# A new opening stage and a new order of the expert gathers in a hybrid decoder trunk

**Profiler page.** How to read it: one execution, slowest core, us unless ns; L and a number is a source line. 1 busy time by engine, 2 the same in 40 slices (tenths; PEclk the granted TensorE clock), 3 DMA queues, 4 the chain that set the end, 5 groups by cost and what they waited for, 6 DMA issues and landing times. The chain is left out here.

```text
span 3440.2 us, 29515 instructions
## 1 busy us (share of the span) xinstructions
PE 2175.2 (63%) x10056; PEld 1189.3 (35%) x10056; DVE 2065.7 (60%) x4390; ACT 403.1 (12%) x753; POOL 2162.0 (63%) x2117
## 2 busy tenths in 40 slices
PE   4858002687756788698837787799774730471077
PEld 3847001445641166334621176333561100110011
DVE  6863999614979177604889077512779459308900
ACT  2234001101100031211100021111110000000000
POOL 2564246676647765577557755367566777777775
PEclk8979555899879998698879998599787975796599
DMA  8657379899999999999999999689999999999999
GB/s 339 230 189 294 138 249 382 336 416 385 375 415 356 395 383 419 349 419 419 406 382 347 412 382 419 252 350 395 355 412 329 391 419 420 420 420 420 420 419 366
DMA packets 347310, 1257.64 MB, mean 366 GB/s; under 512 B 38416, under 2 KB 40592, under 8 KB 347168
## 3 DMA queue, kind: packets, MB, share of 16 engines
q0 software_dynamic: 294912, 1073.87, 78.7%
q1 hardware_dynamic: 45920, 158.87, 11.8%
q10 hardware_dynamic: 6336, 23.07, 1.9%
HBM read 1253.56 MB, written 2.10 MB: 365 GB/s over the span
## 5 line engine op out<-in xcount | busy, mean ns | idle before, releaser
L1550 POOL DMA_INDIRECT ring<-in_u,idx x1024 | 967.3, 945 | 665.0 <-DVE dots L858 425.4
L858 DVE CUSTOM_DVE_ANT_0 ring<-ring,h_now 128x1024 f32<-128x1024 f32 x976 | 1160.3, 1217 | 295.2 <-DMA ring<-in_u,idx 287.5
L1550 POOL DMA_INDIRECT ring<-in_v,idx_by_k x1024 | 1011.5, 988 | 408.0 <-issue 248.2
L336 PE MATMUL acc<-ring,spread 128*32 128x512 f32 x4096 | 934.0, 611 | 505.1 <-DMA ring<-in_v,idx_by_k 502.3
L336 PEld LDWEIGHTS acc<-ring,spread 128*32 128x32 f32 x4096 | 218.1, 110 | 1124.2 <-issue 1113.0
L422 PE MATMUL bank<-hT,wring 128*128 128x256 f32 x2048 | 461.1, 388 | 12.4 <-ACT tmp L1353 12.4
L422 PEld LDWEIGHTS bank<-hT,wring 128*128 128x128 f32 x2048 | 396.5, 195 | 79.7 <-issue 23.7
L1181 DVE TENSOR_REDUCE f_nm<-bank 128x1 f32<-128x128 f32 (+3 forms) x64 | 31.3, 491 | 324.9 <-PE bank L652 324.8
L1563 POOL TENSOR_TENSOR ring<-ring,htok 128x1024 f32<-128x1024 f32 x48 | 133.4, 2793 | 125.3 <-DMA ring<-in_mt 125.2
L858 DVE CUSTOM_DVE_ANT_0 ring<-ring,htok 128x1024 f32<-128x1024 f32 x48 | 57.4, 1226 | 248.5 <-DMA ring<-in_u,idx 248.1
L1353 ACT ACTIVATE tmp<-bank 128x256 f32<-128x256 f32 (+3 forms) x212 | 90.5, 436 | 507.6 <-PE bank L422 364.0
(11 more groups left out here) (159 smaller groups left out, 2214.3 us busy)
## 6 DMA issues: line engine op xcount, KB each, us to landing
wring<-in_wt SPq DMA_DIRECT2D x224, 512.0 KB, 6.6
ring<-in_mt SPq DMA_DIRECT2D x68, 512.0 KB, 9.0
ring<-in_mt ACTq DMA_DIRECT2D x44, 512.0 KB, 5.1
ring<-in_u,idx POOLq DMA_INDIRECT x1024, 10.9
ring<-in_v,idx_by_k POOLq DMA_INDIRECT x1024, 7.5
xT<-in_xt SPq DMA_DIRECT2D x1, 2048.0 KB, 8.3
out_xt<-xT SPq DMA_DIRECT2D x2, 1024.0 KB, 10.1
htok<-in_crow SPq DMA_DIRECT2D x1, 512.0 KB, 9.1
```

Source lines behind the costliest of these rows:

```text
L336: mm = pe.matmul(acc[g * QUAD:(g + 1) * QUAD, c], spread[:, g, t * QUAD:(t + 1) * QUAD], ring[:, slot_of(s, i), 512 * c:512 * (c + 1)], st ...
L858: dve.tensor_tensor_reduce(u, u, h, 1.0, 0.0, ALU.mult, ALU.add, dots[:, b % 2, k:k + 1]).then_inc(sem["dot_ready"], 1)
L1550: pool.indirect_dma_start(ring[:, slot_of(s, i)], None, table, bass.IndirectOffsetOnAxis(ap=rows, axis=0))\
```

**Old kernel.**

| | before |
|---|---|
| time, median of 3 runs | 3442.72 us (3442.32 to 3444.39) |
| the profiled execution: its time, its span | 3442.35 us, 3440.2 us |
| busy PE / PEld | 2175.2 us (63%) / 1189.3 us (35%) |
| busy DVE | 2065.7 us (60%) |
| busy ACT | 403.1 us (12%) |
| busy POOL | 2162.0 us (63%) |
| moved by DMA | 1257.64 MB, mean 366 GB/s |
| of it by the gathers' queue | 1073.87 MB, in 294912 packets |

**Reference program.**

```python
D_MODEL, SEQ = 1024, 512
PEER_HEADS, PEER_NKEYS, PEER_TOPK, PEER_TOKBLOCK = 8, 128, 16, 128

def peer_ffn(h, w_q, sub_keys, u_tab, v_tab):
    ...
    def block(xb):                                    # 128 tokens
        q = (xb @ w_q).reshape(TB, PH, 2, PEER_DQ // 2)
        s = jnp.einsum('thpd,hpnd->thpn', q, sub_keys).astype(F32)
        s_half, i_half = lax.top_k(s, K)
        cand = (s_half[:, :, 0, :, None] + s_half[:, :, 1, None, :]).reshape(TB, PH, K * K)
        top_s, top_c = lax.top_k(cand, K)
        i0 = jnp.take_along_axis(i_half[:, :, 0], top_c // K, axis=-1)
        i1 = jnp.take_along_axis(i_half[:, :, 1], top_c % K, axis=-1)
        idx = i0 * NK + i1
        gate = jax.nn.softmax(top_s, axis=-1)
        a = jax.nn.gelu(jnp.einsum('td,thkd->thk', xb, u_tab[idx]).astype(F32), approximate=False)
        w = (gate * a).astype(xb.dtype)
        return jnp.einsum('thk,thkd->td', w, v_tab[idx])

def reference(x, c, ...):
    for layer in range(DEPTH):                        # 2: GLA, then FoX
        if layer == N_A_LAYERS:
            kv_shift, kv_scale = jnp.split(c @ kv_mod_w + kv_mod_b, 2, axis=-1)
            shared = fox_shared_kv(adaln(x, kv_shift, kv_scale), fox_w_kvf, fox_b_f, fox_k_norm)
        mod = c @ mod_w[layer] + mod_b[layer]
        sh1, sc1, g1, sh2, sc2, g2 = jnp.split(mod, 6, axis=-1)
        h = adaln(x, sh1, sc1)
        ...                                           # mix = gla_mixer(h) or fox_mixer(h)
        x = x + g1[:, None, :] * mix
        h = adaln(x, sh2, sc2)
        x = x + g2[:, None, :] * peer_ffn(h, peer_w_q[layer], peer_sub_keys[layer],
                                          peer_u[layer], peer_v[layer])
    return x
```

**Modification.** The opening stage is rebuilt. GpSimd's and ScalarE's part of the modulation is gone: VectorE now reduces 76 tiles, in a ring of 12 slots, and TensorE computes the last 36 columns from 36 weight tiles, behind the scores of the first routing. The multiplication that makes `g_kl` moves from GpSimd to VectorE, in both halves. The projections of a routing come in four groups of 4, each followed by its scores for both blocks, and block 0 is routed by VectorE group by group. In every routing the 256 candidates per head become 64, whose names are worked out with more small operations. The steps of a half are ordered as U of both blocks, then V of both, where it was U, V, U, V; the switch from the SBUF to the PSUM copy of the tokens comes at the 9th step of a block instead of the 4th.

```diff
@@ -69,22 +72,20 @@
 NQUAD = P // QUAD
 LEAD = 3

-
-
-
-DVE_SLOTS, POOL_SLOTS = 8, 4
-BY_POOL = 48
-MODS_DVE = [*range(40), *range(40 + BY_POOL, NMOD)]
-MODS_POOL = [*range(40, 40 + BY_POOL)]
-
-MODS_AFTER = {5: (24, 25), 6: (26, 27), 7: (28, 29), 8: (30, 31), **{9 + i: (32 + i,) for i in range(4)},
-              **{14 + i: (36 + i,) for i in range(8)}, **{24 + i: (44 + i,) for i in range(8)},
-              **{34 + i: (52 + i,) for i in range(8)}, **{43 + i: (60 + i,) for i in range(4)}}
-
-SEMS = """x_loaded mask_loaded mixed const_loaded col_loaded small_loaded tile_started c_loaded mod_used
- mod_scaled mod_summed mods_ready sq_ready ms_ready rms_ready xn_ready h_ready hk_ready gate_abs gate_soft level_gap
+H_FROM = 8
+
+
+
+
...
@@ -241,8 +258,7 @@
             b0, b1 = TBH * q, TBH * q + 1
             u0, u1 = ([("U", b, i) for i in range(BLOCK_STEPS)] for b in (b0, b1))
             v0, v1 = ([("V", b, i) for i in range(BLOCK_STEPS)] for b in (b0, b1))
-            STEPS += u0 + u1[:LEAD]
-            STEPS += v0[:-LEAD] + u1[LEAD:] + v0[-LEAD:] + v1
+            STEPS += u0 + u1 + v0 + v1
             WINDOW_END.append(len(STEPS))
         at_step = {x: n for n, x in enumerate(STEPS)}
         u_end = {at_step["U", b, BLOCK_STEPS - 1]: b for b in range(TBH * 2 * NHALF)}
@@ -250,6 +266,8 @@
         gelu_at = {n + 1: b for n, b in u_end.items()}
         turn_at = {n + LEAD: b for n, b in u_end.items()}
         sums_at = {n + (b % TBH == 0): b for n, b in v_end.items()}
+
+        spread_at = {at_step["V", b - 1, BLOCK_STEPS - 1] if b % TBH else n: b for n, b in turn_at.items()}

         used_up, of_kind = [], {"U": 0, "V": 0}
...
@@ -556,28 +574,37 @@
                         pe.wait_ge(sem["h_ready"], before + half * 4 + i + 1)
                         mm = pe.transpose(b[:, i * P:(i + 1) * P], hT[:, half * 4 + i, tb * P:(tb + 1) * P], ident)
                     done(mm, name)
-                for j in range(HP):
-                    project(TILES[f"pq{l}"] + j, f"pq{r}.{j}", hT)
-                fill_gap(1)
-                taken(pe, f"pq{r}.{HP - 1}")
-                for tb in range(TBH):
-                    for kt in range(2):
-                        w, _ = tile(TILES[f"keys{l}"] + kt)
-                        for half in range(2):
-                            name = f"s{r}.{tb}.{2 * kt + half}"
-                            b = bank(name, 2 * kt + half)
-                            for i in range(4):
-                                mm = pe.matmul(b[:, i * P:(i + 1) * P],
-                                               r_q[:, kt * 8 + half * 4 + i, tb * P:(tb + 1) * P],
-                                               w[:, half * 4 + i], start=True, stop=True)
-                                if half == 0 and i == 0:
-                                    mm.then_inc(sem["tile_started"], 1)
-                            done(mm, name)
+                for g in range(HP // GROUP):
+                    mine = range(GROUP * g, GROUP * (g + 1))
+                    for j in mine:
+                        project(TILES[f"pq{l}"] + j, f"pq{r}.{j}", hT)
+                    fill_gap(1)
+                    taken(pe, f"pq{r}.{mine[-1]}")
+                    w, _ = tile(TILES[f"keys{l}"] + GROUP * g // DC)
+                    for tb in range(TBH):
+                        name = f"s{r}.{tb}.{g}"
+                        b = bank(name, tb)
+                        for i, j in enumerate(mine):
+                            mm = pe.matmul(b[:, i * P:(i + 1) * P], r_q[:, j, tb * P:(tb + 1) * P], w[:, j % DC],
+                                           start=True, stop=True)
+                            if i == 0 and tb == 0:
+                                mm.then_inc(sem["tile_started"], 1)
+                        done(mm, name)
                 if r == 0:
-
-
+                    mods()
                     open_block()
                     fill_gap(48)
+
+            def mods():
+
+                b = bank("mod_pe", 3)
+                for i in range(NMOD - MODS_DVE):
+                    w, _ = tile(TILES["mod_pe"] + i)
+                    for c in range(DC):
+                        mm = pe.matmul(b[:, i:i + 1], w[:, c], col[:, COL_C + c:COL_C + c + 1], start=c == 0, stop=c == DC - 1)
+                        if c == 0:
+                            mm.then_inc(sem["tile_started"], 1)
+                done(mm, "mod_pe")
...
@@ -712,26 +740,24 @@

...
             def mods(d):

-                if d >= DVE_SLOTS:
-                    sp.wait_ge(sem["mod_used"], d - DVE_SLOTS + 1)
-                sp.dma_start(ring[:, d % DVE_SLOTS], mt[MODS_DVE[d]]).then_inc(m_ready[d % DVE_SLOTS], 16)
+                if d >= NSLOT:
+                    sp.wait_ge(sem["mod_used"], d - NSLOT + 1)
+                sp.dma_start(ring[:, d % NSLOT], mt[d]).then_inc(m_ready[d % NSLOT], 16)

             sp.dma_start(xT[:], xt.rearrange("(c p) t -> p c t", p=P)).then_inc(sem["x_loaded"], 16)
             sp.dma_start(c_row, crow).then_inc(sem["c_loaded"], 16)
             sp.dma_start(const[:], consts).then_inc(sem["const_loaded"], 16)
-            for d in range(DVE_SLOTS):
+            for d in range(NSLOT):
                 mods(d)
             sp.dma_start(col[:], cols).then_inc(sem["col_loaded"], 16)
-            for d in range(DVE_SLOTS, 2 * DVE_SLOTS):
+            sp.dma_start(wsmall[:].rearrange("p a c n -> p (a c n)"), small).then_inc(sem["small_loaded"], 16)
+            sp.dma_start(wg2[:], wgate).then_inc(sem["small_loaded"], 16)
+            for d in range(NSLOT, 16):
                 mods(d)
             for j in range(WR):
                 weights(j)
             sp.dma_start(view(tmp, 7168, 8 * P), masks).then_inc(sem["mask_loaded"], 16)
-            sp.dma_start(wsmall[:].rearrange("p a c n -> p (a c n)"), small).then_inc(sem["small_loaded"], 16)
-            sp.dma_start(wg2[:], wgate).then_inc(sem["small_loaded"], 16)
-            for i in range(POOL_SLOTS):
-                sp.dma_start(ring[:, DVE_SLOTS + i], mt[MODS_POOL[i]]).then_inc(m_ready[DVE_SLOTS + i], 16)
-            for d in range(2 * DVE_SLOTS, 3 * DVE_SLOTS):
+            for d in range(16, 28):
                 mods(d)
             at = max(MODS_AFTER) + 1
             for j in range(WR, at):
...
             def mod_batch(first, count):

                 dve.wait_ge(sem["mod_used"], mods_done[0])
-                if first + count > MODS_POOL[0]:
-                    dve.wait_ge(sem["mod_summed"], BY_POOL)
                 at = slice(first, first + count)
+                if first + count == NMOD:
+                    full(dve, "mod_pe")
+                    freed(dve.tensor_copy(mod[:, MODS_DVE:], bank_of("mod_pe")[:, 0:NMOD - MODS_DVE]), "mod_pe")
+                    taken(dve, "mod_pe")
                 link(dve.tensor_tensor(mod[:, at], mod[:, at], col[:, COL_MODB + first:COL_MODB + first + count], ALU.add))
                 dve.tensor_scalar(mod1[:, at], mod[:, at], 1.0, None, ALU.add).then_inc(sem["mods_ready"], 1)

@@ -820,9 +848,9 @@
                     mods(10)
                     dve.wait_ge(sem["col_loaded"], 16)
                     mod_batch(0, 16)
-                    mods(2)
+                    mods(6)
                 if key == ("route", 0, 0):
-                    mods(12)
+                    mods(14)

             def add_residual(l, hf, names, gate_at, signal, before=lambda: None):

@@ -848,9 +876,9 @@
                     return
                 if j == 0:
                     begin(b)
-                if j == LEAD:
+                if j == H_FROM:
                     dve.wait_ge(sem["h_loaded"], 2 * (b + 1))
-                h = htok[:, b // TBH % 2, b % TBH] if j < LEAD else h_now[:].rearrange("p a b -> p (a b)")
+                h = htok[:, b // TBH % 2, b % TBH] if j < H_FROM else h_now[:].rearrange("p a b -> p (a b)")
                 for i in range(PAIR):
                     landed(dve, s, i)
                     u = ring[:, slot_of(s, i)]
...
@@ -995,8 +1023,10 @@
                     if lev == 0:
                         taken(dve, f"k{g}.3")
                     dve.wait_ge(sem["level_exp"], 7 * g + lev + 1)
-                    dve.tensor_tensor(g_ql, g_q, g_e.rearrange("p (a b) -> p a b", a=GLA_H), ALU.mult)\
-                       .then_inc(sem["ql_ready"], 1)
+                    dve.tensor_tensor(g_ql, g_q, e3, ALU.mult).then_inc(sem["ql_ready"], 1)
+                    dve.tensor_tensor(g_kl, g_k, e3, ALU.mult).then_inc(sem["kl_ready"], 1)
+                    if g == 0:
+                        mods(1)
                 bv = g_b.rearrange("p (n t) -> p n t", n=GLA_H * TBH)
                 dve.wait_ge(sem["kl_ready"], 8 * g + 7)
                 dve.wait_ge(sem["ql_ready"], 8 * g + 7)
@@ -1004,12 +1034,13 @@
                                   bv[:, :, P - 1:P].to_broadcast([P, GLA_H * TBH, P]), bv, ALU.subtract)\
                    .then_inc(sem["last_gap"], 1)
                 keep(6)
```

(229 more changed lines are left out.)

74 lines of the change are left out of this document (22 added, 52 removed).

**Predicted.** The end was taken to be set by when the first gather starts and how near gathers run to the DMA's 420 GB/s. Gains of 65 + 20 + 10 + 30 - 7 = 118 us gave 3,325 us, range 3,255 to 3,395.

**Outcome.** New time over old: 1.0224, so slower.

| | before | after |
|---|---|---|
| time, median of 3 runs | 3442.72 us | 3521.23 us (3518.1 to 3521.27) |
| the profiled execution: its time, its span | 3442.35, 3440.2 us | 3518.1, 3516.3 us |
| busy PE / DVE / POOL | 2175.2 / 2065.7 / 2162.0 us | 2395.8 / 1967.2 / 2001.3 us |
| first gather issued at | 398.5 us | 323.3 us |

The ratio is 1.0224, 95% interval 1.0201 to 1.0247: slower by 2.2%. The opening is 75 us shorter, and 151 us are lost behind it, with less work for VectorE and GpSimd.

The account below looks back on a forecast made before the run.

Parts of the forecast that it names:

- the order gives 30 us back: Behind the first gather: with attention wholly in U steps and routing in V steps, 30 of 270 us lost return.
- Slower, if VectorE becomes the limit of the U steps: 128 U steps with a whole attention: 60 us lost in each of three windows, opening gives only 40; 3,580 us, slower 0.05.
- The opening: Ahead of the first gather: 25 us off up to the routing's projections, 40 by routing by group; gather 65 us earlier.
- Fewer candidates and the first window: Routing with 64 candidates: 20 us over seven blocks; first window without GpSimd's stalls in the second GLA: 10 us.
- The 36 tiles beside the first gathers: Start of the gathers: 19 MB of weight tiles, 45 us at 420 GB/s, load where DMA has room; 7 us charged.

**Why the prediction was wrong.**

**The main cause.** The new order of the steps made the kernel slower. Put back to the old order, the changed kernel took 3388.4 us in place of 3521.2; put alone into the kernel before, the new order took it from 3441.9 to 3552.7 us. Of the 111 to 133 us three fifths to two thirds lie in the 512 gathers beside the second FoX attention. A second cause is the address of the gathers' ring: with 224 bytes of padding in front of it, and nothing else, the changed kernel took 3474.9 us. Against these 133 and 46 us stands a real gain of 100 us: with both put right the rest of the change ran in 3337.8 us, and the kernel before in 3437.6 us beside it.

**The step that failed: "the order gives 30 us back".** It was argued from engines' busy shares: attention into U steps, routing into V steps where VectorE is idle. What counts is how many gathers pass while an attention unit (one head of one block) runs. A static program issues them by credit. The 31 units of the second FoX attention, before and after (length, PE, PEld, DVE, ACT, POOL with its gathers, clock, DMA share, GB/s):

```profile
2169.80:2430.90 261.10, 245.32 (x979) 95.72 (x977) 76.48 (x165) 42.83 (x98) 150.50 (x158) 0.82 0.83 320
```

```profile
2151.60:2391.40 239.80, 201.43 (x491) 100.10 (x489) 123.71 (x250) 42.85 (x98) 77.81 (x78) 0.53 0.54 178
```

Before, 158 gathers passed in 261 us, after 78 in 240 us. 80 gathers fewer at 1.25 us are 100 us of transfers to be made up elsewhere, for an attention that is 21 us shorter: 79 us, and the 512 gathers of this window took 82 us more. The first FoX attention gives (79 x 1.25) - 58 = 41 us in the same way, and its window grew by 38. Some 12 and 8 of these 82 and 38 us are the ring's address, though, so the cleaner pair is the two orders with the ring aligned on both sides. There the second attention passed 80 gathers in 243 us where it had passed 158 in 258, which makes (78 x 1.25) - 15 = 83 us, and the window grew by 86; the first passed 79 in 154 us where it had passed 158 in 215, 38 us by the same sum, and the window grew by 36. The prediction had looked at a V step as a place where TensorE is loaded, and missed that there a unit's credit of 2.9 us buys 7.2 gathers, and 2.5 in a U step. When units among U steps were given 1.35 times the steps they took no longer, 236 us for 104 gathers, and the kernel 45 to 51 us less.

**The clock was left out of that step.** Among V steps a unit had TensorE at 2.4 GHz for most of the time (0.82 in the first row above), among U steps at 1.2 GHz (0.53), though TensorE was busy for 201 of 240 us. Three more matmuls in each unit among U steps, whose results nobody uses, brought the clock to 0.98 and took 24 us off the kernel. The Trainium skill, "TensorE: Matmul & The Clock Gate", section "What's actually happening", says that a monitor of TensorE's recent activity sets its rate; the trace agrees with that, 0.53 against 0.98 with nothing changed but these matmuls. The low clock is therefore part of the order's cost. A unit of 9.1 us would take some 5.4 us at the high clock without the added matmuls, an estimate from the timeline of one unit (7.5 us, less 3.0 us of added matmuls, and 0.9 us of a wait that they fill); its transfers take 3.1 us. That makes the clock a good half of the excess, and not all: with the clock up the DMA still moved 200 GB/s in the attention. In the first FoX attention the clock rose from 0.50 to 0.97 too, and nothing was gained: it took 159 us for 154, and the gathers beside it 6 us more.

**"Slower, if VectorE becomes the limit of the U steps".** This was the prediction's way to a slower kernel, with 3,580 us. The side that the time took was named, but for the wrong engine: VectorE was busy 124 of the 240 us above, and a third more dots did not lengthen them.

**That the DMA keeps its rate was not said, and taken for granted.** The last 512 gathers, beside which neither attention nor routing runs, were issued every 1.287 us and not every 1.251, and the DMA moved 409 GB/s and not 420 there. Eight new columns in an array of constants had moved the ring by 32 bytes. These 512 gathers took 657.6 us, 641.8 with the ring at a multiple of 256 bytes, 639.5 before. The Trainium skill, "DMA: Bandwidth & Descriptors", section "How a descriptor splits into AXI transactions", says that when a descriptor doesn't start at a multiple of 256 bytes, its first transaction starts at the 256-byte boundary below and the bytes ahead of the start are fetched, unused, and still cost. The runs agree with its direction, here with the address shifted that the rows are written to: 2.5% for rows of 4 KB (657.6 against 641.8 us). The padding moved the buffers behind the ring as well; that the ring is what counts is argued from the stretch, which is filled by transfers into it. Whether 64 or 128 bytes would do was not tried.

**The opening: right, its terms off by 16 and 5 us.** 65 us were predicted up to the first gather, 75 measured. The prediction took 25 us off up to the projections of the routing, which started at 280.3 us before and at 239.7 us after: 41 us. It took 40 us off by routing in groups; from there to the first gather it was 118 us before and 84 after: 35 us. That the sum is only 10 us off is so in part because the two errors go opposite ways. VectorE's instructions of 3.36 us beside GpSimd's multiplications are back at 1.22 us, and routing by groups is paced by TensorE, as was said. The same instructions of the first GLA, by VectorE's groups before and then after:

```profile
L988 DVE TENSOR_TENSOR tmp<-tmp 128x1024 f32<-128x1024 f32 x7 | 21.5, 3066 | 0.0
```

```profile
L1016 DVE TENSOR_TENSOR tmp<-tmp 128x1024 f32<-128x1024 f32 x7 | 8.5, 1221 | 0.0
```

TensorE's timeline, the projections of the first routing before, and projections and scores by group after:

```profile
280.34 56.86 PE L422 MATMUL bank<-hT,wring 128*128 128x256 f32 x256
```

```profile
239.72 15.04 PE L440 MATMUL bank<-hT,wring 128*128 128x256 f32 x64
...
257.13 13.98 PE L440 MATMUL bank<-hT,wring 128*128 128x256 f32 x64
271.58 2.05 PE L588 MATMUL bank<-wring,tmp 128*128 128x128 f32 x16 [0.47 <-ACT tmp L1412]
273.47 13.98 PE L440 MATMUL bank<-hT,wring 128*128 128x256 f32 x64
287.92 2.05 PE L588 MATMUL bank<-wring,tmp 128*128 128x128 f32 x16 [0.47 <-ACT tmp L1412]
```

A group takes 16.3 us there, and the first gather is issued 17 us behind the last group's scores (306.3 us): of the 55 us that the routing of block 0 took before, the routing of one group is all that is left in the open. The Trainium skill, "GPSIMD Engine Reference", section "1. Specifications", has GpSimd's SBUF interfaces shared with VectorE and names contention for VectorE instructions with two SBUF inputs; 3.36 against 1.22 us for such a one agrees.

**Fewer candidates and the first window: 30 us predicted, 23 with the 7 charged for the new weight tiles; 24 measured with the old order, 8 with the new.** With both faults put right the kernel gained 100 us, 76 of them ahead of the first gather. (The two profiled executions, whose times lie further apart than the medians, have 34 us and not 24 behind it.) With the new order and an aligned ring on both sides, the rest of the change brought 3552.7 down to 3474.9 us, 78 us, of which 70 lie ahead of the first gather. That VectorE's saving is worth little once routing lies in V steps, where VectorE has time, fits these numbers; it was not tested by itself.

**The 36 tiles beside the first gathers: 7 us charged, no cost seen.** In the first 140 us of gathers GpSimd issued 82, and 80 before. The DMA share, 0.59 to 0.73 over some 60 us of that stretch before, was 1.03 beside the tiles: they went where DMA had room, as was said. What they cost by themselves was not measured; no run leaves them out.

**What to carry to other kernels.**

Where a static program weaves a stream of transfers into compute, count for each stage the transfers that its credit buys against the time that the stage takes; a stage moved beside steps of another price can starve the stream with no engine full. Before forecasting a reorder, look up what else kept TensorE's clock up in the stage that moves. And when a change adds columns to any array in front of a DMA's target, compare the target's address and the rate in a stretch where DMA is the limit: 32 bytes cost 46 us, 1.3% of this kernel.

**What the runs showed of the hardware that was not expected.**

- Gathers of 4 KB rows into a ring at 66336 bytes of each partition moved 409 GB/s, at 66304 and 66560 bytes 419 to 420 GB/s, with the same DMA share of 1.03.
- TensorE was granted 1.2 GHz through most of 240 us in which it was busy for 201, by attention matmuls alone, and 0.98 of full speed when a 128x128x512 matmul stood behind each part of a unit. These extra matmuls, whose results nobody uses, made the kernel 24 us faster, all of it in the second FoX attention.
